# Modulation of the second block: folded in the feed-forward rounds, and as rows for the own tokens

## The edit

The sums in `ada` are begun by GpSimd from the bias, spread over a diagonal (identity times bias), so the sum over the partitions has the bias in it. The 16 folds of shift1 and scale1 go into feed-forward rounds 5 to 8, four in each, two and two around a piece of products. The other four modulations are made as rows for the own tokens, four column-tiled matmuls of 512 columns for each pair, ahead of the key slabs; ScalarE copies them, VectorE finishes scale2 with the norm's gain, and the second norm is modulated before it is turned. Of the low part of slab S_KSB + 1 one half is made ahead of the residual and the other behind it. One feature piece of slab S_KML goes ahead of the turning of the keys' heads. The diff is cut; semaphore names and buffer views are left out in places.

```diff
+FOLD_AT = range(5, 9)
+FOLDED = 2 * KT // len(FOLD_AT)
...
 # sync
-            SP.wait_ge(*after("ada_columns_made", 2))
+            SP.wait_ge(*after("mod_rows_made", 2))
             load_own(0)
             load_own(1)
...
                 if n == TAIL_OUT - 1:
+                    SP.wait_ge(*after("mod_rows_finished", 1))
...
 # GpSimd, before the root of the feed-forward's norm
+                if k == ADA_OPENS:
+                    POOL.wait_ge(*after("mem_mixed", TB))
+                    for n in range(ADA_N):
+                        b_ada = cols[:, C_ADA + 2 * KT * n:C_ADA + 2 * KT * n + 2 * KT]
+                        shape = [P, 2 * KT, P]
+                        POOL.tensor_tensor(ada[:, n, :].rearrange("p (k m) -> p k m", m=P), ident[:].unsqueeze(1).to_broadcast(shape),
+                                           b_ada.unsqueeze(2).to_broadcast(shape), ALU.mult).then_inc(sem("ada_opened"), 1)
...
 # TensorE
+                if c in FOLD_AT and 0 in halves:
+                    PE.wait_ge(*after("ada_added", FOLD_AT.index(c) + 1))
...
+            def fold_columns(c, js):
+                PE.wait_ge(*after("ada_summed", KT))
+                for j in js:
+                    at = (FOLDED * FOLD_AT.index(c) + j) * P
+                    ins = mm(ps[:, hidden_bank(c), j:j + 1], ada[:, 0, at:at + P], ones[:, 0:1])
+                if js[-1] == FOLDED - 1:
+                    ins.then_inc(sem("ada_columns_made"), 1)
+
+            def rows_of_own(n):
+                for j in range(QUARTERS):
+                    ins = mm(ps[of_quarter(j), 1 + n, :].rearrange("p (m n) -> p m n", m=2), ones[:, 0:OWN], of_rows(n)[:, :, j])
+                ins.then_inc(sem("mod_rows_made"), 1)
...
-                add_products(c - 2)
+                if c in FOLD_AT:
+                    fold_columns(c, range(0, FOLDED // 2))
+                    add_piece(c - 2, 0, 0)
+                    fold_columns(c, range(FOLDED // 2, FOLDED))
+                    add_piece(c - 2, 0, 1)
+                    add_products(c - 2, (1,))
+                else:
+                    add_products(c - 2)
...
-            PE.wait_ge(*after("ada_summed", ADA_SLABS))
-            fold_ada(range(0, 16))
             add_piece(FF_N - 2, 1, 1)
             add_products(FF_N - 1, (1,))
             x_transposes(MIX2, 4, 0)
-            fold_ada(range(16, 48))
-
-            def second_rows():
-                PE.wait_ge(*after("ada_added", 2))
-                x_transposes(MIX2, 4, 1)
+            PE.wait_ge(*after("residual_added", TB * FF_STAGE + 2))
+            PE.wait_ge(*after("ada_summed", ADA_SLABS))
+            rows_of_own(1)
+            rows_of_own(2)
...
-            for n2, m in enumerate((2, 5)):
-                for k in range(KT):
-                    ...
+            for k in range(KT):
+                at = (k % 2) * P
+                ins = mm(ps[of_quarter(k // 2), 7, at:at + P], cols[:, C_N2 + k:C_N2 + k + 1].to_broadcast([P, OWN]), ident[:])
+            ins.then_inc(sem("norm2_rows_made"), 1)
+            feature_piece(6, S_KML, 0, 0)
             PE.wait_ge(*after("sb_k_normed", 1))
...
 # ScalarE, behind shifted_hi of the second rows
+            for n in range(2):
+                ACTE.wait_ge(*after("mod_rows_made", n + 1))
+                ACTE.activation(mod_copied[n], ps[:, 2 + n, :].rearrange("p (m n) -> p m n", m=2), ACT.Copy).then_inc(
+                    sem("mod_rows_copied"), 1)
...
 # VectorE
-                    ins = DVE.tensor_scalar(ada[:, n, :], ada_raw(m), cols[:, C_SC:C_SC + 1], None, ALU.mult)
                 else:
                     DVE.wait_ge(*after("ada_summed", m))
-                    ins = DVE.scalar_tensor_tensor(...)
-                ins.then_inc(sem("ada_summed"), 1)
+                DVE.scalar_tensor_tensor(ada[:, n, :], ada_raw(m), cols[:, C_SC + k:C_SC + k + 1], ada[:, n, :],
+                                         ALU.mult, ALU.add).then_inc(sem("ada_summed"), 1)
...
+            def add_columns(c):
+                n = FOLD_AT.index(c)
+                columns = cols[:, C_ADA + FOLDED * n:C_ADA + FOLDED * n + FOLDED]
+                DVE.wait_ge(*after("ada_columns_made", n + 1))
+                DVE.tensor_copy(columns, ps[:, hidden_bank(c), 0:FOLDED]).then_inc(sem("ada_added"), 1)
...
+                    if c + 1 in FOLD_AT:
+                        add_columns(c + 1)
                     if c < FF_N - 1:
                         lo(n0 + 5)
...
+            slab_lo_half(S_KSB + 1, 0)
             V.after()
             shifted_norm(2, S_KSB - 1, MIX2, 4, cols[:, C_G1:C_G1 + 8], cols[:, C_ADA:C_ADA + 8],
-                         between=first_modulation, later=lambda: add_ada(1))
+                         between=lambda: slab_lo_half(S_KSB + 1, 1))
...
+            V(DVE.tensor_copy(gate2, mod_last_raw[:, 1]))
+            DVE.scalar_tensor_tensor(scale2, mod_last_raw[:, 0], 1.0, norm2_rows, ALU.add, ALU.mult).then_inc(
+                sem("mod_rows_finished"), 1)
             lo(S_VSB)
...
-            DVE.tensor_scalar(xs_own, h_own, own_var, None, ALU.mult).then_inc(sem("own_normed"), 1)
+            DVE.scalar_tensor_tensor(xs_own, gated, own_var, shift2, ALU.mult, ALU.add).then_inc(sem("own_normed"), 1)
             DVE.wait_ge(*after("own_transposed", 1))
-            V(DVE.tensor_tensor(x_by_feature, ..., of_feature(C_G2), ALU.mult))
-            V.after()
-            DVE.tensor_tensor(x_by_feature, x_by_feature, of_feature(C_ADA + 24), ALU.add).then_inc(sem("own_x_made"), 1)
+            DVE.tensor_copy(x_gained..., ps[:, 0, 0:QUARTER]...).then_inc(sem("own_x_made"), 1)
```

More of the change, by code:

```diff
@@ L123 @@
         (2, STAT_SBY, ALL_ROWS), (1, STAT_PEER, ALL_ROWS)]
-MASKS_AT, ROWS_CLEAR = 2, 10
+MASKS_AT, ADA_OPENS, ROWS_CLEAR = 2, 7, 10
 SCALED = {MIX2: 0}
@@ L353, in program @@
         QUARTER = D // QUARTERS
-        h_own, g1, g2, gated = (h[:, 0, n * QUARTER:n * QUARTER + QUARTER] for n in range(4))
-        gate_both = h[:, 0, QUARTER:3 * QUARTER]
+        h_own, gated = h[:, 0, 0:QUARTER], h[:, 0, 3 * QUARTER:D]
+        mod_first = h[:, 0, QUARTER:3 * QUARTER].rearrange("p (m n) -> p m n", m=2)
+        mod_last = h[:, 1, 0:2 * QUARTER].rearrange("p (m n) -> p m n", m=2)
+        mod_last_raw = carve(OWN_COLS * KT + QUARTER, 2, QUARTER)
+        mod_copied = (mod_first, mod_last_raw)
+        gate1, shift2, scale2, gate2 = mod_first[:, 0], mod_first[:, 1], mod_last[:, 0], mod_last[:, 1]
+        norm2_rows = carve(OWN_COLS * KT, QUARTER)
+        of_rows = lambda n: ada[:, n, :].rearrange("p (m j n) -> p m j n", m=2, j=QUARTERS)
         of_quarter = lambda j: slice(OWN * j, OWN * j + OWN)
@@ L1008, in tensor_program @@
             take(S_KSB + 1)
-            part_products(0, S_KSB + 1, MIX2, 1, 0, second_rows)
+            part_products(0, S_KSB + 1, MIX2, 1, 0, lambda: x_transposes(MIX2, 4, 1))
             for half in range(2):
@@ L1016, in tensor_program @@
             full = full_of(MIX2)
+            PE.wait_ge(*after("mod_rows_copied", 2))
             for k in (4, 5, 6, 7, 0, 1, 2, 3):
@@ L1047, in tensor_program @@
                     ins.then_inc(sem(("sb_k_first_transposed", "sb_k_transposed")[g // 2]), 1)
[L1050 to L1053, removed]
+            PE.wait_ge(*after("mod_rows_copied", 3))
+            feature_piece(6, S_KML, 0, 1)
             PE.wait_ge(*after("sb_q_normed", 1))
@@ L1488, in scalar_program @@
             ACTE.activation(oml, own_columns[:, P:2 * P], ACT.Exp, scale=-1.0).then_inc(sem("ml_o_opened"), 1)
-            ACTE.wait_ge(*after("gate_rows_made", 1))
-            ACTE.activation(gate_both, ps[:, 7, :], ACT.Copy).then_inc(sem("gate_rows_copied"), 1)
+            ACTE.wait_ge(*after("norm2_rows_made", 1))
+            ACTE.activation(norm2_rows, ps[:, 7, 0:QUARTER], ACT.Copy).then_inc(sem("mod_rows_copied"), 1)
             hi(S_VML + 1)
@@ L1872, in ada_add @@
                 if k == 0:
+                    DVE.wait_ge(*after("ada_opened", n + 1))
                     if n == 0:
                         DVE.wait_ge(*after("condition_made", 1))
-                    ins = DVE.tensor_scalar(ada[:, n, :], ada_raw(m), cols[:, C_SC:C_SC + 1], None, ALU.mult)
                 else:
                     DVE.wait_ge(*after("ada_summed", m))
-                    ins = DVE.scalar_tensor_tensor(ada[:, n, :], ada_raw(m), cols[:, C_SC + k:C_SC + k + 1], ada[:, n, :],
-                                                   ALU.mult, ALU.add)
-                ins.then_inc(sem("ada_summed"), 1)
+                DVE.scalar_tensor_tensor(ada[:, n, :], ada_raw(m), cols[:, C_SC + k:C_SC + k + 1], ada[:, n, :],
+                                         ALU.mult, ALU.add).then_inc(sem("ada_summed"), 1)
             residual_rows(1, S_MO + 1, FFN, 4, cols[:, CF:CF + 8], first=(21,), between=lambda: ada_add(0))
@@ L1887, in vector_program @@
             hid = zs[:, 512:1024].rearrange("p (b n) -> p b n", b=TB)
+            def add_columns(c):
```

(34 more changed lines are left out.)

## What the kernel has to compute

```python
mod = jnp.einsum('bd,dm->bm', jax.nn.silu(c), w_ada[l]) + b_ada[l]      # 1024 -> 6 * 1024
shift1, scale1, gate1, shift2, scale2, gate2 = jnp.split(mod[:, None, :], N_MOD, axis=-1)

h = rms_norm(x, g_norm1[l]) * (1 + scale1) + shift1
proj = jnp.einsum('bsd,dn->bsn', h, w_in[l])          # queries, keys, values, gates
...
x = x + gate1 * jnp.einsum('bsm,md->bsd', mixed, w_out[l])

h2 = rms_norm(x, g_norm2[l]) * (1 + scale2) + shift2
x = x + gate2 * peer(h2, w_q_peer[l], sub_keys[l], expert_u[l], expert_v[l])
```

## Baseline

| | before |
|---|---|
| time, median of 3 runs | 572.94 us (572.3 to 573.06) |
| time of the profiled execution | 571.45 us |
| span of its slowest core (of all: 561.0 to 570.2) | 570.2 us |
| granted clock of TensorE on that core, mean | 0.891 |
| busy: TensorE, VectorE, ScalarE, GpSimd | 488.1, 382.8, 212.4, 54.4 us |
| TensorE on the chain that ended last | 68% of the span |
| DMA on that chain | 19% |

### Profiler output for the unedited kernel

How to read it: one execution, slowest core, us unless ns; L and a number is a source line. 1 busy time by engine, 2 the same in 40 slices (tenths; PEclk the granted TensorE clock), 3 DMA queues, 4 the chain that set the end, 5 groups by cost and what they waited for, 6 DMA issues and landing times.

```text
span 570.2 us, 8051 instructions; the slowest of 8 cores (561.0 to 570.2 us)
## 1 busy us (share of the span) xinstructions
PE 488.1 (86%) x3367; PEld 397.1 (70%) x3367; DVE 382.8 (67%) x544; ACT 212.4 (37%) x286; POOL 54.4 (10%) x56
## 2 busy tenths in 40 slices
PE   7999999999999999999999999999999850533334
PEld 4688787888889999999999999976987530100001
DVE  1774586786777998887776985257891279644545
ACT  1753647646527344443434243243522111000000
POOL 0000300202000000000000000002000034432300
PEclk9899999999999999999999998779999995555555
DMA  7994362354089999999999887275659829999996
GB/s 210 331 341 140 143 222 75 147 189 181 0 264 355 306 326 339 340 345 347 334 325 336 298 292 258 82 244 193 252 176 305 330 89 318 328 350 342 343 341 258
DMA packets 22708, 148.17 MB, mean 260 GB/s; under 512 B 3208, under 2 KB 4488, under 8 KB 5520
## 3 DMA queue, kind: packets, MB, share of 16 engines
q1 hardware_dynamic: 17632, 113.05, 57.9%
q0 software_dynamic: 4752, 33.56, 17.0%
q10 hardware_dynamic: 288, 1.05, 0.8%
HBM read 147.39 MB, written 0.13 MB: 259 GB/s over the span
## 4 chain that ended last, share of the span: by engine, by line
PE 68%; DMA 19%; DVE 7%; POOL 2%; issue 2%; ACT 2%; SPq 0%; DVEq 0%
PE psum L543 65%; DMA late_slabs<-in_experts,arena 14%; DMA late_slabs<-in_w_q_peer 3%; PE psum L546 3%; DVE slab_lo L1555 2%; DMA slab_raw<-in_w_in 2%; ACT arena L1382 1%; POOL statistics L516 1%; POOL slab_raw L522 1%; POOL late_slabs L522 0%; DVE arena L1854 0%; DVE statistics L1636 0%; DVE arena L1642 0%; ACT slab_hi L1237 0%; DVE arena L2226 0%
## 5 line engine op out<-in xcount | busy, mean ns | idle before, releaser
L1555 DVE TENSOR_TENSOR slab_lo<-slab_raw,slab_hi 128x2048 fp32r<-128x2048 f32 x60 | 136.4, 2287 | 24.7 <-ACT slab_hi L1237 24.6
L1237 ACT ACTIVATE slab_hi<-slab_raw 128x2048 fp32r<-128x2048 f32 x60 | 113.9, 1908 | 51.9 <-PE psum L543 41.0
L543 PE MATMUL psum<-slab_hi,x_parts 128*128 128x512 f32 x400 | 131.7, 401 | 1.5 <-DVE slab_lo L1555 1.2
L543 PE MATMUL psum<-x_parts,slab_hi 128*128 128x256 f32 x704 | 127.6, 283 | 0.0
L543 PEld LDWEIGHTS psum<-x_parts,slab_hi 128*128 128x128 f32 x704 | 110.4, 192 | 0.8
L543 PE MATMUL psum<-x_parts,slab_lo 128*128 128x256 f32 x352 | 99.6, 283 | 0.0
L543 PEld LDWEIGHTS psum<-slab_hi,x_parts 128*128 128x128 f32 x400 | 76.4, 191 | 18.8 <-issue 2.4
L543 PE MATMUL psum<-slab_lo,x_parts 128*128 128x512 f32 x200 | 78.9, 395 | 0.0
L543 PEld LDWEIGHTS psum<-x_parts,slab_lo 128*128 128x128 f32 x352 | 67.5, 192 | 0.0
L516 POOL TENSOR_TENSOR statistics<-statistics,minus_half 128x2 f32<-128x2 f32 (+4 forms) x15 | 21.0, 1405 | 426.4 <-DVE statistics L1578 195.5
L543 PE MATMUL psum<-slab_raw,arena 128*32 128x256 f32 (+1 forms) x176 | 26.5, 553 | 38.4 <-DVE arena L2215 35.6
(11 more groups left out here) (280 smaller groups left out, 546.7 us busy)
## 6 DMA issues: line engine op xcount, KB each, us to landing
arena<-in_w_ada SPq DMA_DIRECT2D x24, 1024.0 KB, 8.9
slab_raw<-in_w_gu SPq DMA_DIRECT2D x22, 1024.0 KB, 10.2
slab_raw<-in_w_in SPq DMA_DIRECT2D x15, 1024.0 KB, 11.4
slab_raw<-in_w_down SPq DMA_DIRECT2D x11, 1024.0 KB, 11.6
slab_raw<-in_w_out SPq DMA_DIRECT2D x8, 1024.0 KB, 6.2
late_slabs<-in_w_q_peer SPq DMA_DIRECT2D x8, 1024.0 KB, 16.1
arena<-in_w_own SPq DMA_DIRECT2D x4, 1536.0 KB, 12.2
slab_raw<-in_w_mem_kv SPq DMA_DIRECT2D x4, 1024.0 KB, 8.5
```

Of the source, the lines that this page charges most:

```text
L543: return PE.matmul(out, lhsT, rhs, start=start, stop=stop)
L1237: ACTE.activation(slab_hi[:, slot, :], raw[:, slot, :], ACT.Copy).then_inc(hi_made[slot], 1)
L1555: DVE.tensor_tensor(slab_lo[:, slot, :], raw[:, slot, :], slab_hi[:, slot, :].bitcast(f32), ALU.subtract).then_inc(lo_made[slot], 1)
```

## Measured

Faster: a run takes 1.1% less time than it did.

The changed kernel takes 565.9 us (565.37 to 566.88, 4 runs), the kernel before 572.7 us (572.3 to 573.06) beside it: ratio 0.9892, 95% interval 0.9876 to 0.9907, 6.8 us less. Forecast were 562.0 us and 11 us less. The profiled execution took 565.48 us, the span of its slowest core is 564.2 us (all: 554.2 to 564.2).

What follows compares the result with a forecast made beforehand. TensorE was taken to set the end: 19.2 - 4.4 - 1.8 - 1.0 = 12.0 us earlier at the second rows, about 0.7 us lost behind, net 11 us: 572.9 - 11 = 562 us, range 558.5 to 566.5.

Steps and rivals of the forecast that it cites:

- the work at the turning: Between feed-forward and keys: one-column folds of 4.4 and 9.5 us, each followed by 5.3 us at clock 0.50; together 19.2 us.
- the new row matmuls: At the turning: eight column-tiled matmuls of 512 columns replace 32 folds; two steps of such a width take 1.8 us.
- new waits: At the turning: without the folds the norm's chain (residual, squares, root, scaling) is no longer hidden, 1 us.
- The 16 folds in the rounds: In four feed-forward rounds: the first sixteen folds, kept in pairs and fours between wide matmuls, cost 4.4 us; clock expected to hold.
- The openings: On GpSimd: they start long before their first use, so were priced as worth nothing.
- 0.7 us were to be lost: Ahead of the last value slab's end, which frees the last transfers: busy VectorE gets two more operations, about 0.7 us.
- the rest was to move along: Behind the turning: the transfers and the gathers behind them move along with the rest.
- The way to a slower kernel that was named: Clock falls in four rounds, 2.65 us each, and once more at the turning: 13.3 us, giving 575 us; slower 0.04.

## Review

### Why the forecast was right in direction and too large

The forecast was 562.0 us, between 558.5 and 566.5; measured are 565.9 us. Its claim was that the work at the turning, 48 one-column matmuls and the halved clock behind them, was the price to be saved. That holds, and it is the main cause of the gain: the turning falls from 34.5 to 19.95 us, by 14.55 us. Adding 32 such unread matmuls to the changed kernel lengthens it by 12.0 us again, and 11 wide matmuls of about the same duration by 9.4 us, so it matters that they are narrow: their clock falls to 0.50 and that of the wide ones stays at 1.00. The order of the norm, the residual and the half slab made little of it: with those unchanged the added matmuls give most of it back.

Point by point:

- The turning was forecast to shrink by 19.2 us (13.9 us of folds and 5.3 us of half clock) less 1.8 us for the new row matmuls and 1.0 us of new waits, 16.4 us. Measured are 14.55 us in the median and 16.0 us on core 4, from 36.0 to 20.0. The row matmuls took 1.92 us, and TensorE idles for 0.6 us at the turning of the changed kernel's core 0, for 0.3 us on core 4 before. What went wrong is the reading of one core for all: the rows were those of the profiled, slowest core, and before the change the cores took from 33.0 to 36.1 us. From the slowest core before to the slowest core after it is 16.1 us, close to the forecast. A core with a short turning, core 1 before the change, has its 16 first folds in 3.63 us, not 4.37, and no half clock behind them (the granted clock is the 1.00 in the second line):

```profile
346.99 3.63 PE L543 MATMUL psum<-ones,arena 128*128 128x1 f32 x32
```

```profile
351.00:356.00 5.00, 5.00 (x29) 4.05 (x27) 4.15 (x5) 0.53 (x2) 0.55 (x1) 1.00 0.72 243
```

- The 16 folds in the rounds were forecast to cost 4.4 us. They cost 3.6 us (161.0 to 164.6 us), at full clock (1.00 from 190 to 350 us on every core), as expected. The term was too large because the row that it was read from, 16 folds in 4.37 us, had its last 1.2 us at a granted clock of 0.50; at 1.00 they take 3.63 us. The same folds put back in one group at the turning gave the rounds their 161.0 us again and lengthened the turning by 5.2 us; the kernel then took 566.6 us, which the scatter of its runs does not set apart from 565.9.
- The openings (GpSimd's writing of the bias into the three tiles of sums) were priced at nothing because they start long before their first use. This step failed, and in the medians it is the largest part of the missing gain: 3.05 us. They do not delay what uses them but what runs beside them. From 153 to 168 us VectorE's subtractions of two SBUF operands take 3.4 and 4.6 us in place of 2.3. There, between the memory attention and the feed-forward, VectorE had too little time to spare: TensorE, busy for all of the 23.7 us before, now waits 2.25 us in this stretch. VectorE's first sum of the modulation, longer because it now adds to an opening (2.34 us for 1.28 us), lies on the chain there too, but by itself costs nothing: with the sum kept and two openings moved away the stretch is 23.7 us again. With the openings taken out (and the bias with them) the stretch is as before and the kernel takes 563.2 us; with two of them made behind the norm's root it takes 567.2 us, since they slow down the low parts ahead of the first hidden chunk in the same way (5.1 us for 2.3, and that stretch grows from 8.2 to 12.8 us). The Trainium skill, "SBUF — State Buffer", section "Who interferes with whom", states that a VectorE instruction with two SBUF inputs contends with a GpSimd instruction that reads SBUF, and that one with at most one SBUF input, outside the two-port modes, does not. The trace agrees: the residual (1.21 us) and the gains (1.28 us), with one operand in PSUM, keep their time beside the same openings.
- Behind the turning 0.7 us were to be lost, for two more operations on VectorE ahead of the last value slab, which would start the last transfers later; the rest was to move along. This step failed too, though the 1.05 us measured to the first gather are near it: the number met by luck. From the turning of the keys to the issue of the last output weights it is 0.6 us longer (19.1 to 19.7), but the last transfers are issued no later than before, counted from the squares of the keys (52.6 us before, 52.2 after in the median). The loss is behind their issue and on half of the cores. Cores 0, 3, 5 and 6 take 26.4 to 28.2 us from there to the first gather, where the late cores before the change (0, 2, 4 and 7) took 23.7 to 24.6; the others take about 22 to 23 us in both kernels. On the late cores the queries are copied 18.1 to 19.4 us after that issue, for 17.0 to 17.8 us before, and from the copy to the first gather they take 7.7 to 8.8 us for 6.7, with the clock at 0.50, which it reached after TensorE had waited for the last transfers. Small unread matmuls in that wait held the clock at 1.00 and took the kernel to 565.3 us, 0.6 us less, within the scatter, but they took 3.4 us of TensorE themselves and brought the early cores to the first gather 2.2 to 2.9 us later. Why the transfers take longer on the late cores was not tested and stays open.

The sum as forecast: 16.4 - 4.4 - 0.7 = 11.3 us, given as 11. As measured, in the medians: 14.55 - 3.6 - 3.05 - 1.1 = 6.8 us. Along the slowest core of each trace it is 16.1 at the turning, less 3.6 in the rounds, 3.1 for the openings and 5.2 to the first gather (the spans, 570.2 and 564.2 us, differ by 6.0, as core 0 also began these stretches 2.3 us earlier and took 0.5 us more behind them); by that count the loss behind the turning is the largest. One trace of each kernel does not say which count is the better one.

The way to a slower kernel that was named, a clock that falls in the four rounds, did not come: the rounds grew by 3.6 us in all, which is the sixteen folds' own time.

### What to carry to other kernels

Work moved to an idle engine has two prices: when its result is there, and what it slows down while it runs. Look up the operations of the other engines in its window, and put long GpSimd work that reads SBUF where no VectorE work with two SBUF operands is waited for or has little time to spare. Count narrow matmuls with the clock that they cost within their group and behind it, and make rows for few tokens by column-tiled matmuls with a constant stationary operand where that is possible. Before a stretch of one core is taken for the kernel, read it on all cores: here it ranged over 3 us at the turning and over 7 us behind it. A median over the cores can hide a loss of the late ones, and the late ones set the time.

### What the runs showed of the hardware

- Three GpSimd multiplications of 128 x 2048 take 14.87 us together, two 9.24 us, one 3.62 us with one low part beside it, and the low part of a slab (two SBUF operands, 2.29 us) takes up to 5.13 us beside them. Three openings and the two low parts done between them are 3 x 3.62 + 2 x 2.29 = 15.4 us one after the other, near the 14.87 measured, as if the two engines took turns, an instruction at a time.
- 32 one-column matmuls (64 passes) took 8.97 to 10.31 us, by core, with the granted clock at 0.50 before they ended and behind them, and TensorE busy all the time; 11 of 512 columns took 9.71 us and left it at 1.00. After 16 one-column matmuls (3.63 us) it held on some cores and fell on others, with the turning from 23.5 to 26.8 us on the cores of one kernel.
- It also fell in a wait: on core 0 TensorE waited 2.63 us for the last transfer of the queries, having waited 1.07 us for the one ahead, and the clock was 0.50 from 446 to 452 us. The Trainium skill, "TensorE: Matmul & The Clock Gate", section "HAM oscillation — how this bites in real kernels", describes waits for DMA between matmuls that let the clock drop each time; the windows of core 0 agree, for the one drop that they show, and so do those with the wait filled, at 1.00.
